# Output projection of a hybrid decoder layer as single-pass products of high and low parts

**Profile.** How to read it: one execution, slowest core, us unless ns; L and a number is a source line. 1 busy time by engine, 2 the same in 40 slices (tenths; PEclk the granted TensorE clock), 3 DMA queues, 4 the chain that set the end, 5 groups by cost and what they waited for, 6 DMA issues and landing times.

```text
span 346.5 us, 6244 instructions; the slowest of 8 cores (344.7 to 346.5 us)
## 1 busy us (share of the span) xinstructions
PE 337.9 (98%) x2512; PEld 320.1 (92%) x2512; DVE 176.2 (51%) x389; ACT 152.9 (44%) x279; POOL 88.8 (26%) x79
## 2 busy tenths in 40 slices
PE   8989999999999999999999999999999999999993
PEld 7989999999999987888888999999999999999992
DVE  1374889999733423444555441166443444434442
ACT  1163665103224824566655003486545455454524
POOL 3020551404332201200000111164444324443220
PEclk9999999999999999999999999999999999999998
DMA  5999999884443205954401999998999999990001
GB/s 148 322 331 328 317 331 323 235 251 129 123 121 123 61 2 135 311 166 168 133 0 35 255 321 307 342 363 279 291 326 314 303 315 335 309 333 13 1 2 61
DMA packets 20765, 74.16 MB, mean 214 GB/s; under 512 B 2304, under 2 KB 2560, under 8 KB 20352
## 3 DMA queue, kind: packets, MB, share of 16 engines
q1 hardware_dynamic: 20592, 73.50, 67.2%
q10 hardware_dynamic: 144, 0.26, 0.2%
HBM read 73.22 MB, written 0.52 MB: 213 GB/s over the span
## 4 chain that ended last, share of the span: by engine, by line
PE 90%; DMA 4%; SPq 2%; ACT 1%; issue 1%; DVE 0%; ACTq 0%
PE psum L1579 25%; PE psum L1326 14%; PE psum L1294 9%; PE psum L1293 9%; PE psum L1295 9%; DMA early_raw<-weights 4%; PE psum L1541 4%; PE psum L1598 3%; PE psum L1604 3%; PE psum L1600 3%; PE psum L1374 2%; PE psum L1511 2%; PE psum L1468 2%; PE psum L1451 1%; PE psum L1498 1%; SPq L685 1%
## 5 line engine op out<-in xcount | busy, mean ns | idle before, releaser
L1579 PEld LDWEIGHTS psum<-hn_normed,raw 128*128 128x128 f32 x672 | 78.3, 190 | 1.7
L1579 PE MATMUL psum<-hn_normed,raw 128*128 128x130 f32 x672 | 78.4, 274 | 0.0
L642 POOL TENSOR_TENSOR slab_lo<-raw,slab_hi 128x768 fp32r<-128x768 f32 x24 | 43.6, 1818 | 66.3 <-ACT slab_hi L931 66.3
L1326 PE MATMUL psum<-xg,raw 128*128 128x130 f32 (+2 forms) x368 | 47.5, 287 | 0.7 <-DMA raw<-weights 0.7
L1326 PEld LDWEIGHTS psum<-xg,raw 128*128 128x128 f32 x368 | 46.0, 196 | 1.3 <-DMA raw<-weights 1.2
L1255 DVE SCALAR_TENSOR_TENSOR acc<-psum,cols,acc 128x128 f32<-128x128 f32 x48 | 16.8, 351 | 46.9 <-ACT acc L962 46.9
L962 ACT ACTIVATE acc<-psum,cols 128x128 f32<-128x128 f32 x48 | 19.3, 453 | 29.7 <-PE psum L1579 29.5
L1293 PE MATMUL psum<-x_hi,wk_hi 128*128 128x256 f32 (+1 forms) x80 | 25.1, 314 | 0.0
L931 ACT ACTIVATE slab_hi<-raw 128x1024 fp32r<-128x1024 f32 x24 | 24.9, 1042 | 0.0
L1295 PE MATMUL psum<-x_hi,wk_lo 128*128 128x256 f32 (+1 forms) x80 | 24.3, 304 | 0.0
L1294 PE MATMUL psum<-x_lo,wk_hi 128*128 128x256 f32 (+1 forms) x80 | 24.3, 304 | 0.0
(11 more groups left out here) (202 smaller groups left out, 664.4 us busy)
## 6 DMA issues: line engine op xcount, KB each, us to landing
raw<-weights SPq DMA_DIRECT2D x114, 512.0 KB, 7.7
early_raw<-weights SPq DMA_DIRECT2D x13, 512.0 KB, 15.2
x_past<-x_past SPq DMA_DIRECT2D x2, 1024.0 KB, 17.1
raw<-weights SPq DMA_DIRECT2D x6, 256.0 KB, 8.3
x_past<-x_past SPq DMA_DIRECT2D x1, 1088.0 KB, 20.1
final_g<-final_norm SPq DMA_DIRECT2D x1, 512.0 KB, 7.1
x_past<-x_past SPq DMA_DIRECT2D x1, 384.0 KB, 11.4
own_block<-x_own SPq DMA_DIRECT2D x1, 324.0 KB, 3.6
```

The lines of the kernel that those rows point to most:

```text
L642: e.tensor_tensor(slab_lo[j % SPLITS][:, part], raw_of(("down", j))[:, :, :].rearrange("p k n -> p (k n)")[:, part], slab_hi[j % SPLITS][: ...
L1326: last = e.matmul(psum[:, unit_bank(u), 0:TC - t0], w[:, k, :], xg[:, k, t0:TC], start=k == 0, stop=k == KC - 1)
L1579: last = e.matmul(psum[:, UP_BANKS[j % 3] + which, 0:T], w[:, k, :], normed[:, k, :], start=k == 0, stop=k == KC - 1)
```

**Old kernel.**

| what | value |
|---|---|
| timed, median of 3 | 347.29 us (347.21 to 347.92) |
| the profiled execution's own time | 348.3 us |
| its span, slowest core (all cores) | 346.5 us (344.7 to 346.5) |
| granted TensorE clock, mean by core | 0.996 to 1.000 |
| TensorE busy | 337.9 us, 98% of the span |
| VectorE / ScalarE / GpSimd busy | 176.2 / 152.9 / 88.8 us |
| share of TensorE in the chain that ended last | 90% |
| first and last start of a product of the output projection | 204.4 and 219.5 us |
| DMA share from 204.3 to 219.5 us | 0.99, at 323 GB/s |
| VectorE, sum into `mixed`, 128x130 (median of 8) | 284 ns |

**Task.**

```python
h = rms_norm(x_with_meta, norm1)
u_conv, u_pool, q, k, v, gates = split(h @ w_in)
y_a = conv_module(u_conv)                 # GLU, 31 taps, layer norm, silu, @ w_conv_out + b_conv_out
y_b = pool_mixer(u_pool)                  # trailing means, a small product, * pool_scale
y_c = stick_breaking_attention(q, k, v) @ w_attn_out
g = sigmoid(gates)                        # three gates of 1024 channels
mixed = g[0] * y_a + g[1] * y_b + g[2] * y_c
x = x + mixed @ w_o                       # the output projection, 1024 x 1024
x = x + gated_conv_mlp(rms_norm(x, norm2))    # 1024 -> 2 x 3072, 3 taps, gelu, * , 3072 -> 1024
return rms_norm(x, final_norm)[:, 16:]
```

**Modification.**

- The 64 float32 products of the output projection become 128 float32r products. For each block k, the high part of the weights is multiplied by the high and low parts of `mixed` side by side (`mixed_pair`, 260 columns), and the low part of the weights by the high part of `mixed` (130 columns, added to the first half of the bank).
- The product of ones ahead of each unit is left out.
- ScalarE copies the high parts of the 8 weight slabs (1024 columns each) and of the 8 blocks of `mixed`. The high parts of the weights lie in the tiles of the down projection's splits, and the low part of slab m in the slot of a raw slab.
- The low parts of slabs 0, 1, 3, 5 and 7 are made by GpSimd (0 after its fifth gate addition, 1 after its sixth, the others after the last), those of slabs 2, 4 and 6 by VectorE, which also makes the low parts of `mixed`.
- `h2` takes two additions per block in place of one.

```diff
--- before.py
+++ after.py
@@ -67,6 +67,12 @@
 RESTED = FIRST_LAG + 1
 
 REST_BEFORE = (0, 3, 6)
+
+OUT_HIGH_FIRST = 3
+
+OUT_LOW_DVE = (2, 4, 6)
+
+OUT_LOW_AFTER_ADD = {4: 0, 5: 1}
 
 LAST_ROW = 96
 
@@ -413,11 +419,12 @@
             assert late[0] <= R_ATT
             return place(name, shape, at, dtype)
 
-        mixed = take_late("mixed", [P, KC, T])
-        y_sq = place("y_sq", [P, DM], late[0] - size([P, KC, T]))
+        mixed_pair = take_late("mixed_pair", [P, KC, 2, T], f32r)
+        y_sq = place("y_sq", [P, DM], late[0] - size([P, KC, 2, T]))
         h2 = take_late("h2", [P, KC, T])
         y = place("y_sb", [P, DM], late[0] - size([P, KC, T]))
         sq_h = take_late("sq_h", [P, KC, T])
+        mixed = place("mixed", [P, KC, T], late[0] - size([P, KC, T]))
         hn2_normed = place("hn2_normed", [P, KC, T], late[0] - size([P, KC, T]))
         rstd2 = take_late("rstd2", [P, T])
         hn2 = take_late("hn2", [P, KC, T])
@@ -439,12 +446,18 @@
 
 
 
+        def out_hi(m):
+
+            return (slab_hi + slab_lo)[m]
+
         n_base = (nc.sbuf_usable_end - base[0]) // SLOT
+        slot_at = [base[0] + i * SLOT for i in range(n_base)]
 
         R_EARLY_SLOTS = R_VALUE + size([P, KC, PAST_MAX]) + size([P, NT, P])
         n_early = (R_ATT - R_EARLY_SLOTS) // SLOT
         slots = [take(f"raw{i}", [P, KC, P]) for i in range(n_base)]
         slots += [place(f"early_raw{i}", [P, KC, P], R_EARLY_SLOTS + i * SLOT) for i in range(n_early)]
+        slot_at += [R_EARLY_SLOTS + i * SLOT for i in range(n_early)]
         last_early = {}
         slot_of, before, free, loaded = {}, {}, [(i, None) for i in range(len(slots))], 0
         for name in release_order(s):
@@ -466,6 +479,8 @@
             for at in places:
                 free.append((len(slots), name))
                 slots.append(place(f"raw{len(slots)}", [P, KC, P], at))
+                slot_at.append(at)
+        out_lo = [place(f"out_lo{m}", [P, DM], slot_at[slot_of[("out", m)]], f32r) for m in range(KC)]
         loads_before = {}
         for i, name in enumerate(STREAM):
             loads_before[name] = len([n for n in STREAM[:i] if slot_of[n] == slot_of[name]])
@@ -527,6 +542,9 @@
 
         rest_mm, rest_gated, rest_mixed = sem("rest_mm"), sem("rest_gated"), sem("rest_mixed")
         branch_mm, gated_done, mixed_done = sem("branch_mm"), sem("gated_done"), sem("mixed_done")
+        mixed_hi_done, mixed_lo_done = sem("mixed_hi_done"), sem("mixed_lo_done")
+        out_hi_done, out_lo_pool, out_lo_dve = sem("out_hi_done"), sem("out_lo_pool"), sem("out_lo_dve")
+        h2_part = sem("h2_part")
         out_mm, h2_done, sq_h_done, ss2_mm = sem("out_mm"), sem("h2_done"), sem("sq_h_done"), sem("ss2_mm")
         sq_h_sum, std2_done, rstd2_done = sem("sq_h_sum"), sem("std2_done"), sem("rstd2_done")
         hn2_done, hn2_normed_done = sem("hn2_done"), sem("hn2_normed_done")
@@ -641,6 +659,14 @@
         def slab_low(e, j, part, done):
             e.tensor_tensor(slab_lo[j % SPLITS][:, part], raw_of(("down", j))[:, :, :].rearrange("p k n -> p (k n)")[:, part],
                             slab_hi[j % SPLITS][:, part].bitcast(f32), ALU.subtract).then_inc(done, 1)
+
+        OUT_LOW_POOL = [m for m in range(KC) if m not in OUT_LOW_DVE]
+
+        def out_low(e, m):
+            e.wait_ge(out_hi_done, m + 1)
+            e.tensor_tensor(out_lo[m][:, :], raw_of(("out", m))[:, :, :].rearrange("p k n -> p (k n)"),
+                            out_hi(m)[:, :].bitcast(f32), ALU.subtract)\
+                .then_inc(out_lo_dve if m in OUT_LOW_DVE else out_lo_pool, 1)
 
         own_half = KC + KC // 2 * TC
 
@@ -761,6 +787,10 @@
             for m in range(KC):
                 e.wait_ge(rest_gated, m + 1)
                 e.tensor_tensor(gate[:, 0, m, :], gate[:, 0, m, :], gate[:, 1, m, :], ALU.add).then_inc(rest_mixed, 1)
+                if m in OUT_LOW_AFTER_ADD:
+                    out_low(e, OUT_LOW_AFTER_ADD[m])
+            for m in OUT_LOW_POOL[len(OUT_LOW_AFTER_ADD):]:
+                out_low(e, m)
 
 
             for m in range(1, KC):
@@ -936,6 +966,20 @@
                 if j >= G_RING:
                     e.wait_ge(down_mm, j - G_RING + 1)
                 e.activation(g_hi[j % G_RING][:, :], g[j % 2][:, :], ACT.Copy).then_inc(g_hi_done, 1)
+
+            def out_high(m):
+
+                e.wait_ge(*arrived(("out", m)))
+                e.activation(out_hi(m)[:, :], raw_of(("out", m))[:, :, :].rearrange("p k n -> p (k n)"), ACT.Copy)\
+                    .then_inc(out_hi_done, 1)
+
+            for m in range(OUT_HIGH_FIRST):
+                out_high(m)
+            for m in range(KC):
+                e.wait_ge(mixed_done, m + 1)
+                e.activation(mixed_pair[:, m, 0, :], mixed[:, m, :], ACT.Copy).then_inc(mixed_hi_done, 1)
+                if m + OUT_HIGH_FIRST < KC:
+                    out_high(m + OUT_HIGH_FIRST)
 
             for m in range(KC):
 
@@ -1212,6 +1256,11 @@
                 e.wait_ge(gated_done, m + 1)
                 e.tensor_tensor(mixed[:, m, :], gate[:, 0, m, :], gate[:, 2, m, :], ALU.add).then_inc(mixed_done, 1)
 
+            def mix_low(m):
+                e.wait_ge(mixed_hi_done, m + 1)
+                e.tensor_tensor(mixed_pair[:, m, 1, :], mixed[:, m, :], mixed_pair[:, m, 0, :].bitcast(f32),
+                                ALU.subtract).then_inc(mixed_lo_done, 1)
+
             for m in range(KC):
                 bank = branch_bank(m)
                 e.wait_ge(rest_mm, m + 1)
@@ -1224,13 +1273,21 @@
                     .then_inc(gated_done, 1)
                 if m >= 1:
                     mix(m - 1)
+                if m >= 2:
+                    mix_low(m - 2)
             mix(KC - 1)
+            mix_low(KC - 2)
+            mix_low(KC - 1)
+            out_low(e, OUT_LOW_DVE[0])
 
 
             for m in range(KC):
                 e.wait_ge(out_mm, m + 1)
-                e.tensor_tensor(h2[:, m, :], branch_bank(m)[:, 0:T], x_own[:, m, LEFT:TC], ALU.add)\
-                    .then_inc(h2_done, 1)
+                e.tensor_tensor(h2[:, m, :], branch_bank(m)[:, 0:T], x_own[:, m, LEFT:TC], ALU.add).then_inc(h2_part, 1)
+                e.wait_ge(h2_part, m + 1)
+                e.tensor_tensor(h2[:, m, :], branch_bank(m)[:, T:2 * T], h2[:, m, :], ALU.add).then_inc(h2_done, 1)
+                if m + 1 < len(OUT_LOW_DVE):
+                    out_low(e, OUT_LOW_DVE[m + 1])
 
             def g_low(j):
                 e.wait_ge(g_hi_done, j + 1)
@@ -1530,16 +1587,23 @@
                 branch_att(m)
 
             for m in range(KC):
-                w = slab_of(("out", m))
+                w_high, w_low, bank = out_hi(m), out_lo[m], branch_bank(m)
+                e.wait_ge(out_hi_done, m + 1)
+                if m in OUT_LOW_DVE:
+                    e.wait_ge(out_lo_dve, OUT_LOW_DVE.index(m) + 1)
+                else:
+                    e.wait_ge(out_lo_pool, OUT_LOW_POOL.index(m) + 1)
                 if m >= BRANCH_BANKS:
                     e.wait_ge(h2_done, m - BRANCH_BANKS + 1)
-                rest(branch_bank(m))
                 for k in range(KC):
                     if m == 0:
 
-                        e.wait_ge(mixed_done, max(k, BRANCH_BANKS) + 1)
-                    last = e.matmul(branch_bank(m)[:, 0:T], w[:, k, :], mixed[:, k, :], start=k == 0,
-                                    stop=k == KC - 1)
+                        e.wait_ge(mixed_lo_done, max(k, BRANCH_BANKS) + 1)
+                    rows = slice(k * P, (k + 1) * P)
+                    e.matmul(bank[:, 0:2 * T], w_high[:, rows], mixed_pair[:, k, :, :].rearrange("p a t -> p (a t)"),
+                             start=k == 0, stop=k == KC - 1, skip_group_check=True)
+                    last = e.matmul(bank[:, 0:T], w_low[:, rows], mixed_pair[:, k, 0, :], start=False, stop=k == KC - 1,
+                                    skip_group_check=True)
                 last.then_inc(out_mm, 1)
 
 
```

**After the run.** New time over old: 1.0351, so slower.

The kernel after takes 359.94 us (median) against 347.61 us before: 1.0351 times, 95% interval 1.0336 to 1.0365, so 12.3 us more. The forecast was 348.0 us with a range up to 349.0 us.

A forecast was written before the change was run, and what follows sets the result against it. TensorE, busy without a gap where the change acts, was taken as the bound. Entry +1.2 us and units -0.4 us gave +0.8 us on 347.3 us: likeliest 348.0 us, range 345.9 to 349.0 us.

The forecast's parts named there:

- The time of a unit: Output projection on TensorE: 1.85 us per unit against 1.91 us before, the seven units behind the first gaining about 0.4 us.
- The entry: First output unit: last `mixed` pair ready near 207.1 us, unit ending near 207.4 instead of 206.2 us, 1.2 us lost.
- the last two gate additions would be late: GpSimd, before the output projection: adds 6 and 7 near 205.3 and 205.8 us, the last at 204.26 us before.
- The low parts of the later units in time: Output projection: weight low parts for units behind the first come in time, with no loss added to the sum.
- the second addition of `h2` hidden: Output projection: the second addition per unit of `h2` hides behind the first up projection, with no loss added.
- The other side that I named as strongest: Output projection: narrow pass costs about 0.07 us, unit 1.5 us, seven gain 2.7 us, time 345.8 us; faster given 0.28.

**Why the prediction was wrong.**

The main cause: while GpSimd made the low parts of the output weights (subtractions of 1024 columns, 2.4 us each), VectorE's short operations with two inputs in SBUF were held until they ended. VectorE's sums and low parts of `mixed`, 0.28 us each alone, took up to 2.45 us; on core 5 TensorE waited 8.4 us in the first output unit and ran at the half clock from 206.8 to 220.1 us. With GpSimd's five operations cut to 8 columns and the number and widths of TensorE's products as in the change, the kernel took 0.9987 times the time before (0.9953 to 1.0021), so the whole 12.3 us hang on them. With the same work on every engine, but placed so that the two seldom meet, the undisturbed cores (those with a mean granted clock above 0.97) took 346.3 to 348.2 us against 344.7 to 346.5 us before and 356.6 to 357.9 us with the change.

Point by point:

- The time of a unit was right. I forecast 0.12 us for a product of 260 columns and 0.11 us for one of 130 columns, read as the time of the weight load, 1.85 us for a unit. At full clock the trace with the change shows pairs 0.23 us apart (222.06 to 222.28 us), eight of them 1.85 us. The starts of the two products of a pair are uneven (0.16 us behind the wide one, 0.06 us behind the narrow one), but their weight loads (PEld) are evenly spaced, here on core 5:

```profile
222.00 0.19 PEld L1603 LDWEIGHTS psum<-mixed_pair,slab_hi 128*128 128x128 f32 x1
222.11 0.19 PEld L1605 LDWEIGHTS psum<-mixed_pair,out_lo 128*128 128x128 f32 x1
```

  So each product costs about 0.115 us, the spacing of its load, at 130 columns as at 260, and the three-pass form gained next to nothing over the float32 products (0.224 us each) and the product of ones. On its fast weight loads the Trainium skill, page "TensorE: Matmul & The Clock Gate", section "Weight-path perf modes — Fast Weight Load (FWL) and DoubleRow", says that they are on when the number of weights is 128 and the input type is not FP32. No run here shows on which side of that rule float32r stands; its loads are spaced no closer than the records of the float32 products (0.112 us), which fits a load that is not shortened.
- The entry, the delay of the first output unit, was the step that failed. I priced it at +1.2 us: GpSimd's own delay of the gate additions, and behind the last addition VectorE's sum, ScalarE's high part and VectorE's low part at "about 0.3 us or a little more each". It cost about 10 us without the clock. Each operation was priced alone, from rows in which nothing ran beside it. In the trace with the change the last sum took 2.43 us, the last two low parts 2.63 us together, and the low part before them 2.44 us. With GpSimd's three low parts behind the last addition started only after VectorE's chain, about half of the loss went (the median of the undisturbed cores of one die was 350.6 us, against 344.5 us for the kernel before on the same chip).
- That the last two gate additions would be late was right, the size and the reason were not. On core 5 the last one started at 206.72 us, 3.6 us later than on the same core before; I had put it 1.1 us late, behind GpSimd's own low parts. But GpSimd stood idle for 0.75 to 0.95 us ahead of each of the last three additions: the low parts between the additions held VectorE, and with it the gate products that GpSimd's next addition waits for. Two such GpSimd operations in the kernel before, with no other change, stretched two of VectorE's sums to 1.97 and 1.25 us and cost nothing (344.8 to 345.5 us on the undisturbed cores): the branch stage has slack for that much.
- The clock was not in the sum at all. With the three waits filled with float32 products of 128 columns the clock stayed at 1.00 and the undisturbed cores took 354.2 to 354.8 us, 2 to 3 us less than with the waits left empty. That is 10 us over the kernel before on the same chip (344.5 us), which is the price of the entry above.
- The low parts of the later units in time, and the second addition of `h2` hidden: both came out so. TensorE has no wait on either in the trace with the change, and the up projection follows the last output product without a gap. The late first unit left GpSimd more time for them than I had counted on, so this was an easy test.
- The other side that I named as strongest, a narrow pass that costs only its columns, did not come (0.23 us a pair and not 0.19 us), and the range left no room for a loss of this size.

The trace of before had the warning. Its timeline, 196 to 204.5 us, core 0, shows one gate addition of GpSimd and one sum of VectorE that meet:

```profile
196.50 0.46 POOL L763 TENSOR_TENSOR gate<-gate 128x130 f32<-128x130 f32 x1 [0.75 <-DVE gate L1220]
196.62 0.49 DVE L1213 TENSOR_TENSOR mixed<-gate 128x130 f32<-128x130 f32 x1
```

The same sum takes 0.28 us where GpSimd is idle; its eight records ran from 282 to 564 ns. I had taken the median, 284 ns, and left the spread aside. A sum that takes up to twice as long when it starts beside a GpSimd operation of 0.46 us was the hint of what one of 2.4 us would do. The Trainium skill, page "GPSIMD Engine Reference", section "8. Key points", states it as a rule: GpSimd shares its SBUF interfaces with VectorE, and contends with VectorE's instructions that have two SBUF inputs. The traces agree: 0.28 us became 2.45 us with both inputs in SBUF, and stayed 0.28 us for an addition with one input in PSUM while GpSimd was busy.

**What to carry to other kernels.**

Before work is moved to GpSimd, list the VectorE operations with two SBUF inputs that will run in the same stretch, and price each with the length of the GpSimd operation that it may meet; a spread between shortest and longest record of one shape is the sign to look for. Long GpSimd operations go where VectorE reads PSUM or has slack, and behind, not beside, the last short links of a chain that TensorE waits for. When a change makes TensorE wait for some microseconds (here 2.9 us and more), add the products behind the wait at the half clock to the sum; behind waits of 0.8 and 0.4 us the granted clock stayed at 1.00.

**What the runs showed of the hardware.**

- The hold is nearly complete for short operations: VectorE's subtraction of 130 columns ended 0.16 us behind the GpSimd operation that it met. Between two long ones both pay: VectorE's 1024 columns took 3.08 us in place of 1.22 us, GpSimd's 5.71 us for two in place of 4.74 us. These numbers fit the two taking turns, and the one that starts first was not slowed. With GpSimd's last three low parts started behind VectorE's chain, VectorE's began first and took its usual 1.22 us, and GpSimd's took 3.29 us in place of 2.41 us (core 5):

```profile
207.05 1.22 DVE L667 TENSOR_TENSOR out_lo<-raw,slab_hi 128x1024 fp32r<-128x1024 f32 x1
207.21 3.29 POOL L667 TENSOR_TENSOR out_lo<-raw,slab_hi 128x1024 fp32r<-128x1024 f32 x1 [1.31 <-DVE mixed_pair L1262]
```

- Products of 2 columns, put into the three waits, kept TensorE's queue busy without a gap, and the granted clock still fell from 1.00 to 0.50, so that 36 of them took 7.6 us; float32 products of 128 columns in the same places held 1.00. The Trainium skill, page "TensorE: Matmul & The Clock Gate", section "What's actually happening", has throttled as the default state that activity releases. The fill of 128 columns agrees; the one of 2 columns shows that a full queue alone did not keep the clock up.
